# A two-layer mixture-of-experts block: experts one by one in blocks of 32 rows over four column groups, instead of pairs in blocks of 64

## The chip, the cores and the metric

The kernel runs on one core of a Trainium2 chip. The metric is the device time of one execution in microseconds, lower is better. Times before and after are medians of several runs; the profile is of one execution.

## The reference, cut to what matters

The reference computes two transformer layers in float32. A layer has a mixer (layer 0: grouped attention beside an mLSTM; layer 1: differential attention beside latent attention), a residual, and a mixture of experts. Layer 0's mixture sees 1280 tokens (256 of context), layer 1's 1024, of 1024 numbers each. There are 32 experts with an inner width of 512; each token takes its best two of one group of eight.

```python
def moe(tokens, w_router, b_router, w1, w3, w2):
    scores = jax.nn.sigmoid(tokens @ w_router)
    ...  # best group by its two best biased scores, then the two best experts e_idx in it
    gate = scores at e_idx, divided by their sum
    ...  # assignments sorted by expert
    def expert_block(args):
        xb, e = args
        return (jax.nn.silu(xb @ w1[e]) * (xb @ w3[e])) @ w2[e]
    return einsum('tk,tkd->td', gate, y[dest_assign])
```

An expert has 3 x 512 x 1024 weights, 6.29 MB; all 32 of a layer are 201 MB, read once a layer. With 2560 and 2048 assignments an expert has 80 and 64 rows in the mean, between 10 and 196.

## The kernel before, in words

The program runs stage by stage, each a block in which five engines work on their own queues and meet by semaphores: modulation, the even projection, mLSTM, even attention, output mix, then `ffn` for layer 0, then `odd_front`, `odd_attend`, a mix, and `ffn` for layer 1 with `combine` at its end.

`ffn` opens one block that holds `route` and `experts`. In `route` (L2225) VectorE picks experts for all tokens, counts them, sorts the experts by count (`perm`), and builds a table of rounds and a place for each assignment. From the places come a one-hot `low` (row in a block) and `high` (block), and TensorE multiplies them into `list`: for each round, the token of each of 128 rows (L2339). Beside it TensorE makes six chunks of later modulation vectors (four in layer 0, two in layer 1; L128, 32 columns of weights at each of four column groups, L135 turns them).

`experts` (L2557) takes the sorted experts in pairs, the larger beside the smaller. A round serves one pair: rows 0 to 63 are 64 tokens of the one, rows 64 to 127 of the other, and a pair has as many rounds as the larger needs. Each matmul has 64 columns of weights (tokens) and 512 or 256 moving columns (the expert's matrix), so the array works as two column groups side by side, one for each expert. In a round TensorE does gate (L2668, 8 x 2 of 512), up in two halves (L2680, 2 x 8 x 2 of 256), and down (L2699, 4 x 2 x 2 of 512), every float32 matmul in two passes; between them it turns the hidden rows (L2644) and the next round's x (L2638). ScalarE does tanh of the gate, copies half of x and half of y, and issues the store of 128 rows of y (L2743); VectorE does the products and the other halves; GpSimd gathers the next round's 128 token rows (L2611) once x is turned. The gather and the store have one buffer each.

Weights come through a ring of 20 slots of 1 MB (`R.w`). A pair has 12 chunks: four of w1, four of w3, four of w2, each by two DMAs of 512 KB on SP's queue (L2554), with runs of 2 KB for w1 and w3 and of 4 KB for w2. A slot is free when the last round of its pair has used it; SP waits for `w_used` in the order of chunks.

`odd_attend` has 48 units, in each tile of 128 queries four differential ones (two halves of 64 rows of keys side by side, one job) and two latent ones (whole array, two jobs). For unit n+2 TensorE makes three chunks of scores (L2075), one ahead of each of the first three turns of unit n (L2088), each followed by a group of value products of unit n-1 (L2101). The scores have two PSUM buffers, which VectorE empties.

Of the kernel before, what the change touches and what calls it, by code (L numbers as in the profile page):

```python
# [21 lines left out]
F32 = mybir.dt.float32  # L22
# [7 lines left out]
P = 128  # L30
# [25 lines left out]
NPAIR = NE // 2  # L56
MAXB = 2 * T // HALF + NPAIR - 1
LISTW = MAXB + 1
RING = 20
WORK = 3 * 1024 + 3 * 512 + 96  # L60
PER_PAIR = 12
# [272 lines left out]
def even_project(nc, g, A, L):  # L334
# [5 lines left out]
    with nc.cleanup_on_exit():  # L340
# [31 lines left out]
        with nc.Block() as block:  # L372
# [9 lines left out]
            @block.gpsimd  # L382
            def _(pool):

                pool.memset(zeros[:, :], 0.0).then_inc(zeroed, 1)
                pool.wait_ge(zeroed, 1)
                pool.wait_ge(L.w_in[2], 16)
                rows = g.y_dram.rearrange("(b p) d -> p b d", p=P)
                for half in range(2):
                    pool.dma_start(rows[:, :, half * 512:(half + 1) * 512],  # L390
                                   zeros[:, :].unsqueeze(1).to_broadcast([P, MAXB, 512])).then_inc(filled, 16)
                pool.wait_ge(filled, 32)
# [1625 lines left out]
def odd_attend(nc, g, A, L):  # L2018
# [20 lines left out]
    with nc.cleanup_on_exit():  # L2039
# [13 lines left out]
        with nc.Block() as block:  # L2053
# [8 lines left out]
            def _(pe):  # L2062
# [162 lines left out]
def route(nc, g, A, layer, R, nt, block):  # L2225
# [4 lines left out]
    PIECE = 5  # L2230
# [15 lines left out]
    col_i = sb("col_i", 2, I32)  # L2246
    rounds, first, index = sb("rounds", NPAIR), sb("first", NPAIR), sb("index", NPAIR)
    half, base = sb("half", NE), sb("base", NE)
    place, place_i, lo, hi = sb("place", 2 * nt), sb("place_i", 2 * nt, I32), sb("lo", 2 * nt, I32), sb("hi", 2 * nt, I32)
    lo_f, hi_f = sb("lo_f", 2 * nt), sb("hi_f", 2 * nt)  # L2250
    rank_f, sixty_f = sb("rank_f", 2 * nt), sb("sixty_f", 2 * nt)
    tok, row_no = sb("tok", nt), sb("row_no", P)
    low, high = R.work[:, 0:2 * nt * P], R.work[:, 2 * nt * P:2 * nt * (P + LISTW)]
# [13 lines left out]
    ada_mm, ada_row, ada_turned = s("ada_mm"), s("ada_row"), s("ada_turned")  # L2267
# [9 lines left out]
    def halves(ap):  # L2277
        return ap[:, :].rearrange("p (n h) -> p n h", h=2)

    @block.gpsimd  # L2280
    def _(pool):
        for ap, pattern, base_at, step in ((down[:, :], [[-1, PER]], PER, 0), (index[:, :], [[1, NPAIR]], 0, 0), (number[:, :], [[1, NE]], 0, 0),
                                           (halves(half), [[0, NPAIR], [HALF, 2]], 0, 0), (tok[:, :], [[P, nt]], 0, 1), (row_no[:, :], [[1, P]], 0, 0)):
# [11 lines left out]
    def _(sp):  # L2295
# [4 lines left out]
        for pair in range(2):  # L2300
            e = experts_of(sp, R, pair)
            for q in range(pair * PER_PAIR, min((pair + 1) * PER_PAIR, RING)):
                if q >= HELD and q % 2 == 0:
                    sp.wait_ge(ada_mm, (q - HELD) // 2 + 1)
                load_chunk(sp, A, layer, R, e, pair, q - pair * PER_PAIR)

    @block.tensor
    def _(pe):
# [26 lines left out]

        for a in range(2 * nt):
            if a % PIECE == 0:
                pe.wait_ge(low_in, a // PIECE + 1)
            mm = pe.matmul(ps_l[:, 0:LISTW], low[:, a * P:(a + 1) * P], high[:, a * LISTW:(a + 1) * LISTW], start=a == 0, stop=a == 2 * nt - 1)  # L2339
# [7 lines left out]
    def _(dve):  # L2347
# [3 lines left out]
        dve.memset(ones_e[:, :], 1.0).then_inc(*c.up())  # L2351
        dve.tensor_tensor(te(sel), R.scores[:, 0:nt, :], g.bc["b_router"].unsqueeze(1).to_broadcast([P, nt, NE]), ALU.add).then_inc(*c.up())
        dve.wait_ge(consts, 6)
# [29 lines left out]
        for k, one in enumerate((one1, one2)):  # L2383
# [9 lines left out]
        E_, rk, hf, tw, up_, at, wrap = (col[0:NE, k:k + 1] for k in range(7))  # L2393
# [10 lines left out]
        dve.tensor_copy(col_i[0:NE, 0:1], rk).then_inc(*c.up())  # L2404
        own()
        dve.tensor_scalar(col_i[0:NE, 1:2], col_i[0:NE, 0:1], 1, None, ALU.bitwise_and).then_inc(*c.up())
        own()
        dve.tensor_copy(hf, col_i[0:NE, 1:2]).then_inc(*c.up())
        own()
        dve.tensor_tensor(tw, rk, hf, ALU.subtract).then_inc(*c.up())  # L2410
        own()
        dve.tensor_scalar(up_, tw, -2.0, float(2 * NE - 2), ALU.mult, ALU.add).then_inc(*c.up())
        dve.tensor_scalar(at, tw, 2.0, None, ALU.mult).then_inc(*c.up())
        own()
        dve.tensor_tensor(at, at, up_, ALU.min).then_inc(*c.up())
        own()
        dve.tensor_tensor(at, at, hf, ALU.add).then_inc(*c.up())
        own()
        dve.tensor_scalar(wrap, at, float(NE - 2), -float(NE), ALU.is_ge, ALU.mult).then_inc(*c.up())
        own()  # L2420
        dve.scalar_tensor_tensor(out=at, in0=at, scalar=2.0, in1=wrap, op0=ALU.add, op1=ALU.add).then_inc(*c.up())
# [17 lines left out]
        dve.tensor_scalar(units_i[:, :], units[:, :], float(HALF - 1), None, ALU.add).then_inc(*c.up())  # L2439
        own()  # L2440
        dve.tensor_scalar(units_i[:, :], units_i[:, :], 6, None, ALU.logical_shift_right).then_inc(*c.up())
# [3 lines left out]
        dve.tensor_reduce(rounds[:, :], halves(units), AX.X, ALU.max).then_inc(*c.up())  # L2445
        own()
        dve.tensor_scalar(rounds[:, :], rounds[:, :], 1.0, None, ALU.max).then_inc(*c.up())
        own()
        dve.tensor_tensor_scan(ends[:, 0:NPAIR], ones_e[:, 0:NPAIR], rounds[:, :], 0.0, ALU.mult, ALU.add).then_inc(*c.up())
        own()  # L2450
        dve.tensor_tensor(first[:, :], ends[:, 0:NPAIR], rounds[:, :], ALU.subtract).then_inc(*c.up())
        own()

        dve.scalar_tensor_tensor(out=halves(base), in0=first[:, :].unsqueeze(2).to_broadcast([P, NPAIR, 2]),
                                 scalar=float(P), in1=halves(half), op0=ALU.mult, op1=ALU.add).then_inc(*c.up())
# [22 lines left out]
        dve.scalar_tensor_tensor(out=te(key), in0=ps_d[:, 0:NE].unsqueeze(1).to_broadcast([P, nt, NE]), scalar=2048.0, in1=te(key),  # L2478
                                 op0=ALU.mult, op1=ALU.add).then_inc(*c.up())
# [524 lines left out]
```

## Time and profile before

| | us |
|---|---|
| median of 3 runs (lowest, highest) | 3474.26 (3468.27, 3481.40) |
| profiled execution, its own time | 3469.84 |
| its span | 3467.7 |
| expert stage of layer 0 | 1188 to 1838 |
| odd attention | 2203 to 2601 |
| expert stage of layer 1 | 2814 to 3418 |

Over the span TensorE is busy for 3178.3 us (92%), VectorE for 1439.1 (41%), ScalarE for 838.6 (24%), and DMA moves 195 GB/s in the mean. The two expert stages are 36% of the span. In the page a busy share is a mean over stages with different limits, so a stage is read by itself: its stretch for who is busy, its timeline for the period of a round, its DMA issues for sizes and times to landing. A matmul's shape is given as rows x columns of weights, then the moving tile. Matmul durations overlap, so the price of one is the distance between starts.

### The profile page before, as it was taken

How to read it: one execution, taken by the hardware profiler on the slowest of the kernel's cores; microseconds unless marked ns; L12 is line 12 of the kernel's file. 1: busy time of each engine (PE TensorE's matmuls, PEld its weight loads, DVE VectorE, ACT ScalarE, POOL GpSimd, SP SyncE). 2: the span in 40 equal slices, each digit the busy share in tenths (PEclk: the TensorE clock that was granted, in tenths of full speed). 3: DMA queues.
4: the chain of work that ended last, by engine and by line, in shares of the span. 5: the costliest groups of instructions: out<-in, count | busy, mean ns of one | idle time of the engine just before them, and what ended most of it. 6: DMA issues, size and time to landing. Idle time of an engine off the chain costs nothing. (4 is left out here: it accounts for less than half of the span.)

```text
span 3467.7 us, 48134 instructions
## 1 busy us (share of the span) xinstructions
PE 3178.3 (92%) x17203; PEld 1747.7 (50%) x17203; DVE 1439.1 (41%) x4218; ACT 838.6 (24%) x1611; POOL 260.5 (8%) x324
## 2 busy tenths in 40 slices
PE   7999976899999799999996999899999879999993
PEld 4666635655555444444443455477775434444431
DVE  2334356655564411111113788666656431111113
ACT  1111123466511000000002434456551100000001
POOL 0000005300140000000000000000002000000001
PEclk8999978999999699999998999999999879999997
DMA  9700085200231979999954221100003297899998
GB/s 345 289 24 24 13 315 151 64 1 1 54 131 73 339 274 397 398 397 398 357 212 175 79 79 67 67 1 1 1 1 135 84 351 271 313 397 397 397 398 330
DMA packets 283173, 676.22 MB, mean 195 GB/s; under 512 B 24004, under 2 KB 36468, under 8 KB 282996
## 3 DMA queue, kind: packets, MB, share of 16 engines
q1 hardware_dynamic: 253748, 564.31, 44.0%
q0 software_dynamic: 20176, 76.55, 6.0%
q10 hardware_dynamic: 9072, 33.03, 2.4%
q8 instruction: 106, 1.74, 0.2%
q14 instruction: 71, 0.58, 0.0%
HBM read 579.32 MB, written 94.50 MB: 194 GB/s over the span
## 5 line engine op out<-in xcount | busy, mean ns | idle before, releaser
L2680 PE MATMUL ps_u<-w_ring,work 128*64 128x256 f32 x3392 | 394.2, 385 | 8.4 <-DMA w_ring<-in_w 8.4
L2699 PE MATMUL ps_y<-w_ring,work 128*64 128x512 f32 x1696 | 399.0, 602 | 0.0
L2668 PE MATMUL ps_g<-w_ring,work 128*64 128x512 f32 x1696 | 378.5, 598 | 5.7 <-DMA w_ring<-in_w 5.3
L2680 PEld LDWEIGHTS ps_u<-w_ring,work 128*64 128x64 f32 x3392 | 241.0, 138 | 161.0 <-issue 41.9
L1705 PE MATMUL of_ps_r<-of_w,cat 128*128 128x512 f32 (+1 forms) x608 | 258.5, 582 | 3.0 <-ACT cat L1788 3.0
L423 PE MATMUL ps_r<-w,hT 128*128 128x512 f32 (+1 forms) x640 | 249.6, 546 | 1.5 <-ACT hT L482 1.5
L2668 PEld LDWEIGHTS ps_g<-w_ring,work 128*64 128x64 f32 x1696 | 123.0, 138 | 250.7 <-issue 245.0
L2699 PEld LDWEIGHTS ps_y<-w_ring,work 128*64 128x64 f32 x1696 | 107.6, 136 | 178.1 <-issue 178.1
L2758 DVE SCALAR_TENSOR_TENSOR work<-work,ps_g 128x512 f32<-128x512 f32 x53 | 36.5, 688 | 367.2 <-ACT work L2736 367.2
L1432 PE MATMUL mo_ps_o<-mo_w,mo_cT 128*128 128x512 f32 x416 | 185.2, 597 | 0.4 <-DVE mo_f L1540 0.4
L2159 DVE TENSOR_SCALAR_CACHE_REDUCE oa_sx<-oa_ps_s 128x512 f32<-128x512 f32 (+1 forms) x288 | 160.2, 598 | 54.2 <-PE oa_ps_s L2075 53.1
L1705 PEld LDWEIGHTS of_ps_r<-of_w,cat 128*128 128x128 f32 x608 | 115.9, 194 | 127.7 <-issue 124.0
L423 PEld LDWEIGHTS ps_r<-w,hT 128*128 128x128 f32 x640 | 120.3, 192 | 114.5 <-issue 107.1
L434 PEld LDWEIGHTS ps_ab<-hT,w 128*128 128x128 f32 x1280 | 144.5, 192 | 4.8 <-issue 4.8
L434 PE MATMUL ps_ab<-hT,w 128*128 128x128 f32 x1280 | 144.5, 275 | 0.0
L2728 ACT COPY work<-ps_x 128x512 f32<-128x512 f32 x55 | 32.2, 586 | 434.6 <-PE ps_x L2638 434.6
L2128 ACT ACTIVATE oa_sx<-oa_sx,oa_mins 128x1280 f32<-128x1280 f32 x96 | 130.8, 1363 | 25.3 <-DVE oa_mins L2165 25.3
L2765 DVE COPY work<-ps_t 128x256 f32<-128x256 f32 x106 | 45.1, 425 | 216.4 <-PE ps_t L2644 216.4
L2136 ACT COPY oa_pT<-oa_ps_t 128x512 f32<-128x512 f32 (+1 forms) x192 | 97.1, 515 | 139.0 <-PE oa_ps_t L2088 138.2
L2763 DVE SCALAR_TENSOR_TENSOR work<-work,ps_u 128x256 f32<-128x256 f32 x106 | 44.7, 421 | 205.2 <-PE ps_u L2680 205.2
L1432 PEld LDWEIGHTS mo_ps_o<-mo_w,mo_cT 128*128 128x128 f32 x416 | 79.0, 192 | 97.8 <-issue 96.3
L2736 ACT ACTIVATE work<-ps_g 128x512 f32<-128x512 f32 x53 | 31.6, 597 | 383.9 <-PE ps_g L2668 383.9
(506 smaller groups left out, 4312.1 us busy)
## 6 DMA issues: line engine op xcount, KB each, us to landing
w_ring<-in_w SPq DMA_DIRECT2D x768, 512.0 KB
y_dram<-zeros POOLq DMA_DIRECT2D x2, 14080.0 KB, 66.0
y_dram<-work ACTq DMA_DIRECT2D x53, 512.0 KB, 6.3
ml_staging<-in_w_ada SPq DMA_DIRECT2D x9, 2048.0 KB
w_ring<-in_w_ada SPq DMA_DIRECT2D x6, 2048.0 KB, 13.4
ml_spare<-in_w_ada SPq DMA_DIRECT2D x5, 2048.0 KB
ml_arena<-ml_rows SPq DMA_DIRECT2D x40, 256.0 KB, 4.3
f_dram<-mo_f SPq DMA_DIRECT2D x18, 512.0 KB, 2.8
```

Of the source, the lines that this page charges most:

```text
L423: mm = pe.matmul(ps_r[:, n, 0:cols[1] - cols[0]], hT[:, h, k, :], w[:, k, cols[0]:cols[1]], start=k == 0, stop=k == KD - 1)
L434: mm = pe.matmul(ps_ab[:, h, half, (cc % 4) * P:(cc % 4) * P + P], w[:, k, Z0 + cc * P:Z0 + (cc + 1) * P], hT[:, h, k, :], start=k == 0, s ...
L1432: mm = pe.matmul(ps_o[:, half * 512:(half + 1) * 512], row, w[:, k, half * 512:(half + 1) * 512], start=k == 0, stop=k == KD - 1)
L1705: mm = pe.matmul(ps_r[:, bank[m], 0:b - a], hT[:, n % 2, k, :], w[:, k, a:b], start=k == 0, stop=k == KD - 1)
L2128: act.activation(sx[:, n % 3, part, :], sx[:, n % 3, part, :], ACT.Exp, scale=-1.0, bias=mins[:, n % 3, part, 3:4], accum_out=sums[:, n % ...
L2136: act.copy(pT[:, J % 3, kts[0] * P:(kts[-1] + 1) * P], ps_t[:, (NG_ * J + gi) % 2, 0:len(kts) * P]).then_inc(t_out, 1)
L2159: dve.tensor_scalar(sx[:, n % 3, part, a:b], ps_s[:, k % 2, part, 0:b - a], -SCALE[units[n][1]], BIG, ALU.mult, ALU.min, accum_out=mins[:, ...
L2668: mm = pe.matmul(ps_g[rows, :], xT[:, k, rows], weight(k // 2)[:, h, (k % 2) * DE:(k % 2 + 1) * DE], start=k == 0, stop=k == KD - 1)
L2680: mm = pe.matmul(ps_u[rows, f, 0:256], xT[:, k, rows], weight(4 + k // 2)[:, h, at:at + 256], start=k == 0, stop=k == KD - 1)
L2699: mm = pe.matmul(ps_y[rows, half, :], hT[:, k, rows], weight(8 + k)[:, h, half * 512:(half + 1) * 512], start=k == 0, stop=k == 3)
L2763: dve.scalar_tensor_tensor(out=hr[:, cols], in0=hr[:, cols], scalar=0.5, in1=ps_u[:, f, 0:256], op0=ALU.mult, op1=ALU.mult).then_inc(h_rea ...
L2765: dve.tensor_copy(hT[:, 2 * f:2 * f + 2, :], ps_t[:, f * 256:(f + 1) * 256].rearrange("p (k t) -> p k t", t=P)).then_inc(hT_ready, 1)
```

## The change

- Experts are taken one by one, smallest and largest in turn. A block is 32 rows of one expert, with at least two blocks for each. The 128 partitions hold four quarters of the columns for the same 32 rows: column group n computes gate and up for columns 128n to 128n+127 of the 512 (one matmul of 256 moving columns, half w1, half w3), and y for columns 256n to 256n+255.
- x is gathered as 128 pieces of 1 KB (32 rows in four quarters), four blocks ahead; GpSimd copies a piece to `xs`, from which TensorE turns it.
- down of a block is done one block later, after up of the next. Nothing waits on two halves any more: one tanh, one pair of products, one copy each of x, h and y.
- y of a block is stored as 32 rows of 4 KB from 128 partitions of 1 KB, by ScalarE's queue.
- An expert has six chunks of 1 MB: four with both w1 and w3, two of w2. All runs are 4 KB.
- `route` drops the pairing of neighbours, makes lists of 149 columns instead of 56 (layer 0) and multiplies them at four column groups.
- In `odd_attend` chunks 0 and 1 of the scores are made together ahead of the first turn, chunk 2 ahead of the third.

```diff
-MAXB = 2 * T // HALF + NPAIR - 1
-LISTW = MAXB + 1
+UNIT = 32
+MAXB = 2 * T // UNIT + 2 * NE - 3
+AHEAD = 4
+LISTW = MAXB + 2 * AHEAD
...
 # odd_attend, TensorE
-                        if at < NC and n + 2 < N:
-                            scores(n + 2, at)
+                        if n + 2 < N:
+                            for ci in ((0, 1), (), (2,))[at] if at < 3 else ():
+                                scores(n + 2, ci)
...
 # route
+        dve.tensor_scalar(rounds[:, :], units[:, :], 2.0, None, ALU.max).then_inc(*c.up())
...
-            mm = pe.matmul(ps_l[:, 0:LISTW], low[:, a * P:(a + 1) * P], high[:, a * LISTW:(a + 1) * LISTW], start=a == 0, stop=a == 2 * nt - 1)
+            for q in range(P // UNIT):
+                mm = pe.matmul(ps_l[q * UNIT:(q + 1) * UNIT, 0:LISTW], low[:, a, :], high[:, a * LISTW:(a + 1) * LISTW], start=a == 0, stop=a == 2 * nt - 1)
...
 # load_chunk
+        if c < 4:
+            src = A[("w1", "w3")[h]][layer, bass.ds(e, 1), c * 256:(c + 1) * 256, :].rearrange("o (p k) n -> p (o k n)", p=P)
...
 # experts, GpSimd
+                pool.wait_ge(gathered[at], i * 16 + 16)
+                pool.wait_ge(x_turned, i * AHEAD + (at + 1))
+                pool.sem_inc(xs_free, 1)
+                pool.tensor_copy(xs, xg[:, at * 256:(at + 1) * 256]).then_inc(x_ready, 1)
...
 # experts, TensorE
+        def up(u, gb):
+
+            pe.wait_ge(x_out, gb + 1)
+            pe.wait_ge(h_ready, gb + 1)
+            for c in range(4):
+                take(u, c)
+                w = R.w[:, (u * CHUNKS + c) % RING, :, :]
+                for kk in range(2):
+                    for n in range(QU):
+                        rows = slice(n * UNIT, (n + 1) * UNIT)
+                        at = kk * DE + n * P
+                        mm = pe.matmul(ps_h[rows, :], xT[:, kk, c * UNIT:(c + 1) * UNIT], w[:, :, at:at + P], start=c == 0 and kk == 0, stop=c == 3 and kk == 1)
...
+        def down(u, now):
+
+            pe.wait_ge(y_out, now)
+            pe.wait_ge(hT_ready, now)
+            for i in range(2):
+                take(u, 4 + i)
...
+            if u:
+                up(u, start)
+                turn_h(start)
+                turn_x(start + 1)
+                down(u - 1, start)
+            with pe.Fori(0, more) as b:
+                gb = inside(start + b + 1, 1, MAXB - 1)
+                up(u, gb)
+                turn_h(gb)
+                turn_x(gb + 1)
+                down(u, gb)
...
 # experts, ScalarE
+        def store(now):
+            act.wait_ge(y_done, now)
+            act.wait_ge(y_st, now * 16)
+            act.copy(y, ps_y).then_inc(y_out, 1)
+            act.wait_ge(y_out, now + 1)
+            act.dma_start(R.y_dram[bass.ds(now * UNIT + -UNIT, UNIT), :].rearrange("t (n d) -> n t d", n=QU), y).then_inc(y_st, 16)
...
+        with act.Fori(1, total) as gb:
+            gate(gb)
+            copy_x(gb + 1)
+            store(gb)
...
 # experts, VectorE
+        with dve.Fori(1, total) as gb:
+            copy_h(gb)
+            hidden(gb)
```

## Rows read from the trace of the kernel before

**Rows 1.** Stretches: us, PE, PEld, DVE, ACT, POOL busy, clock, DMA, GB/s.

```profile
1188.00:1838.00 650.00, 649.91 (x3920) 282.87 (x3920) 105.27 (x196) 49.53 (x84) 32.30 (x56) 1.00 0.90 340
...
2817.00:3100.00 283.00, 282.38 (x1696) 122.47 (x1694) 45.20 (x84) 21.23 (x36) 13.84 (x24) 1.00 0.88 333
3100.00:3418.00 318.00, 304.87 (x1800) 130.73 (x1796) 48.27 (x90) 22.45 (x39) 13.84 (x24) 0.97 1.04 398
```

**Rows 2.** Timeline, ScalarE, one round: start, us, engine, line.

```profile
1497.57 0.60 ACT L2736 ACTIVATE work<-ps_g 128x512 f32<-128x512 f32 x1 [7.04 <-PE ps_g L2668]
...
1513.10 0.59 ACT L2740 COPY work<-ps_y 128x512 f32<-128x512 f32 x1 [6.94 <-PE ps_y L2699]
1514.88 0.34 ACTq L2743 DMA_DIRECT2D y_dram<-work  x1
1520.73 0.60 ACT L2736 ACTIVATE work<-ps_g 128x512 f32<-128x512 f32 x1 [7.04 <-PE ps_g L2668]
```

**Rows 3.** Timeline, TensorE and ScalarE, ends of layer 1's expert stage.

```profile
2814.15 9.51 PE L2668 MATMUL ps_g<-w_ring,work 128*64 128x512 f32 x32
...
3417.97 0.59 ACT L2740 COPY work<-ps_y 128x512 f32<-128x512 f32 x1 [7.04 <-PE ps_y L2699]
```

**Rows 4.** Timeline, weight loads and matmuls at four and two column groups.

```profile
812.21 1.04 PE L1140 MATMUL ea_ps_t<-consts_sb,ea_inv 128*64 128x128 f32 x16
...
1163.82 0.12 PEld L128 LDWEIGHTS ps_g<-w_ring,cs 128*32 128x32 f32 x4 [0.45 <-issue]
1164.25 0.12 PEld L128 LDWEIGHTS ps_g<-w_ring,cs 128*32 128x32 f32 x4 [0.31 <-issue]
```

**Rows 5.** Timeline of the turn of h; a 128-column copy in the groups.

```profile
1507.34 0.44 PE L2644 MATMUL ps_t<-consts_sb,work 128*128 128x128 f32 x2
...
1507.81 0.42 DVE L2765 COPY work<-ps_t 128x256 f32<-128x256 f32 x1 [2.39 <-PE ps_t L2644]
...
L556 DVE COPY qk<-ps_r 128x128 f32<-128x128 f32 x10 | 2.9, 292 | 61.6 <-PE ps_r L423 61.6
```

**Rows 6.** Timeline, TensorE, entry of layer 0's first round.

```profile
1186.66 1.12 PE L2638 MATMUL ps_x<-consts_sb,work 128*128 128x128 f32 x4 [0.68 <-ACT work L2728]
1188.04 1.12 PE L2668 MATMUL ps_g<-w_ring,work 128*64 128x512 f32 x2 [0.27 <-issue]
```

**Rows 7.** DMA: page's queue and issue; issue at 1260; queues, 1518.3 to 1520.6.

```profile
q10 hardware_dynamic: 9072, 33.03, 2.4%
...
y_dram<-work ACTq DMA_DIRECT2D x53, 512.0 KB, 6.3
...
y_dram<-work ACTq DMA_DIRECT2D x1, 512.0 KB, 2.6
...
q10 hardware_dynamic: 140, 0.51, 54.7%
q1 hardware_dynamic: 212, 0.42, 46.8%
```

**Rows 8.** DMA packets from 1.5 to 4.4 us.

```profile
DMA packets 260, 0.09 MB, mean 31 GB/s; under 512 B 84, under 2 KB 260, under 8 KB 260
```

**Rows 9.** Timeline, routing of layer 0: one-hot, list matmuls.

```profile
1165.23 1.33 DVE L2509 TENSOR_TENSOR work<-rt_row_no,rt_hi_f 128x1120 f32<-128x1120 f32 x1
...
1168.83 7.36 PE L2339 MATMUL ps_l<-work 128*128 128x56 f32 x40 [1.67 <-DVE work L2516]
```

**Rows 10.** Timeline, TensorE: even attention, then odd.

```profile
799.20 1.99 PE L1119 MATMUL ea_ps_s<-kT,qT 64*128 64x512 f32 x8
801.12 0.44 PE L1131 MATMUL ea_ps_t<-consts_sb,ea_sx 128*128 128x128 f32 x2
...
2411.98 1.13 PE L2075 MATMUL oa_ps_s<-kcT,qcT 64*128 64x512 f32 x4
2413.04 0.66 PE L2088 MATMUL oa_ps_t<-consts_sb,oa_sx 128*128 128x128 f32 x4
```

**Rows 11.** Stretch with TensorE busy three quarters of the time.

```profile
470.00:530.00 60.00, 45.57 (x289) 20.39 (x293) 41.98 (x51) 14.94 (x21) 0.00 (x0) 0.79 0.98 375
```

More of the change, by code:

```diff
@@ L2245, in route @@
     spread, spread2, col = sb("spread", P), sb("spread2", P), sb("col", 16)
[L2246 to L2249, printed above, removed]
+    rounds, first, base = sb("rounds", NE), sb("first", NE), sb("base", NE)
+    place, lo, hi = sb("place", 2 * nt), sb("lo", 2 * nt, I32), sb("hi", 2 * nt, I32)
     lo_f, hi_f = sb("lo_f", 2 * nt), sb("hi_f", 2 * nt)
-    rank_f, sixty_f = sb("rank_f", 2 * nt), sb("sixty_f", 2 * nt)
-    tok, row_no = sb("tok", nt), sb("row_no", P)
-    low, high = R.work[:, 0:2 * nt * P], R.work[:, 2 * nt * P:2 * nt * (P + LISTW)]
+    tok, row_no, quarter = sb("tok", nt), sb("row_no", LISTW), sb("quarter", 1)
+    low = R.work[:, 0:2 * nt * UNIT].rearrange("p (a b) -> p a b", b=UNIT)
+    high = R.work[:, LOWS:LOWS + 2 * nt * LISTW]
     ps_a = R.ps_u[:, 0, :]
@@ L2575, in total_rounds, with inside, span_of @@
+    y_done, y_out, y_st = s("y_done"), s("y_out"), s("y_st")
     def total_rounds(eng):
-        return eng.value_load(R.table[0:1, NPAIR:NPAIR + 1], min_val=NPAIR, max_val=MAXB)
+        return eng.value_load(R.table[0:1, NE:NE + 1], min_val=2 * NE, max_val=MAXB)
+    def inside(v, low, high):
+        return nc.s_assert_within(v, low, high, skip_runtime_bounds_check_because="MAXB rounds at most, two at least for an expert")
+    def span_of(eng, u):
+        entry = eng.value_load(R.table[0:1, u:u + 1], min_val=1, max_val=64 * 256 - 1)
+        return inside(entry // 64, 0, MAXB - 2 * NE) + 2 * u, inside(entry % 64, 1, T // UNIT)
@@ L2578, in _ @@
     @block.sync
     def _(sp):
-        def last_round(pair):
-            entry = sp.value_load(R.table[0:1, pair:pair + 1], min_val=0, max_val=32 * 64 - 1)
-            last = entry // 32 + entry % 32 + pair
-            return nc.s_assert_within(last, 0, MAXB - 1, skip_runtime_bounds_check_because="MAXB rounds at most")
-        for pair in range(1, NPAIR):
-            e = experts_of(sp, R, pair)
-            for c in range(PER_PAIR):
-                q = pair * PER_PAIR + c
+        for u in range(3, NE):
+            e = expert_of(sp, R, u)
+            for c in range(CHUNKS):
+                q = u * CHUNKS + c
@@ L2599, in _ @@
+                if chunk == 0 or (of, chunk) == (0, 0):
+                    start, more = span_of(sp, of)
+                    last = start + more
+                sp.wait_ge(w_used, last * CHUNKS + (2, 3, 4, 5, 12, 13)[chunk])
+                load_chunk(sp, A, layer, R, e, u, c)
         if layer:
-            sp.wait_ge(w_used, last * PER_PAIR + (R.x_chunks[-1] + 2))
+            start, more = span_of(sp, NE - 3)
+            sp.wait_ge(w_used, (start + more) * CHUNKS + 3)
             for n in range(NTL):
@@ L2712, in _ @@
+        pe.wait_ge(R.listed, 1)
+        turn_x(0)
         pe.wait_ge(R.ada_done, 1)
         pe.wait_ge(R.tabled, 1)
-        for pair in range(NPAIR):
-            entry = pe.value_load(R.table[0:1, pair:pair + 1], min_val=0, max_val=32 * 64 - 1)
-            start = nc.s_assert_within(entry // 32, 0, MAXB - NPAIR, skip_runtime_bounds_check_because="MAXB rounds at most, one each for the pairs") + pair
-            rounds = nc.s_assert_within(entry % 32 + 1, 1, 32, skip_runtime_bounds_check_because="each pair has a round")
-            with pe.Fori(0, rounds) as b:
-                round_of(pair, nc.s_assert_within(start + b, 0, MAXB - 1, skip_runtime_bounds_check_because="MAXB rounds at most"))
+        up(0, 0)
@@ new lines, in _ @@
+        turn_x(1)
+        pe.sem_inc(w_used, 2)
+        for u in range(NE):
+            start, more = span_of(pe, u)
+            if u:
[9 more added lines that the diff above has]
+                down(u, gb)
+        total = total_rounds(pe)
@@ L2721, in _ @@
+        turn_h(total)
+        down(NE - 1, total)
+        pe.sem_inc(x_turned, AHEAD)
     @block.scalar
```

333 lines of the change are left out of this document (116 added, 217 removed).

## Prediction

> **What bounds the kernel now.** I read the stretches first [rows 1]: in layer 0's expert stage (1188 to 1838 us) TensorE is busy for all 650 us at a granted clock of 1.00, while DMA moves 340 GB/s against 398 in a stretch where it is full (3100 to 3418). So layer 0 is bound by TensorE and its weights come early; layer 1 is bound by TensorE until about 3100 and then runs beside full DMA. The timeline of ScalarE gives the price of a round: the tanh of two successive rounds start at 1497.57 and 1520.73, 23.16 us apart [rows 2]. Layer 0 has 28 rounds, 648 us; layer 1 has 25, and lasts from its first gate matmul at 2814.15 to the last copy of y at 3417.97, 604 us [rows 3], which is 579 of rounds and 25 of waits for weights. The counts per expert, from the router of the reference on its inputs, give the same 28 and 25 when sorted neighbours are paired and the larger of each pair is rounded up to 64.
>
> **What changes in the work.** By the same counts, blocks of 32 rows with at least two for an expert are 98 in layer 0 and 89 in layer 1. A round was 48 units of 512 columns at two column groups; a block is 48 matmuls of 256 columns at four groups.
>
> *Matmuls.* With 32 columns of weights, four matmuls of 512 start together and the next four 0.43 us later (1163.82, 1164.25) [rows 4]; 256 columns are half of that, 0.215. A float32 matmul is two such passes, so up is 16 quads and down 8: 24 x 0.215 = 5.2 us. That asks for one matmul every 54 ns. The nearest row is a burst of 16 on two groups, 1.04 us with the last one's own 0.27 in it, 51 ns each [rows 4], so I take 5.2. The Trainium skill, TensorE: Matmul & The Clock Gate, "Step-by-step: what each phase is for", names about 62 ns per MATMUL where the sequencer decodes in microcode; the burst is faster than that, so the trace disagrees, and by the rule a block would cost 96 x 8 ns = 0.8 us more.
>
> *Hand-over inside a block.* After up, PE turns h (one transpose), turns x (two), and down waits for VectorE's copy. Before, VectorE started 0.47 us after the first of two transposes (1507.34, 1507.81), so 0.36 after a single one; the copy of 128 columns is 0.29 [rows 5]; with 0.2 for changing the array's mode and waking, 0.85 us of no matmul. The x transposes (now of every second column) hide in it; bounds 0.6 to 1.1.
>
> *Between blocks.* The sequencer takes the branch, the registers, and for an expert its table entry. Now a round's long matmuls hide all of it. The one place that shows it is the first round: from the last group of transposes at 1186.66 to the first gate matmul at 1188.04, 1.4 us [rows 6], with 0.7 of transposes in it. So it is 0 to 1.4 per block, and a queue of short matmuls hides less than before; I take 0.5. TensorE's price of a block is then 5.2 + 0.85 + 0.5 = 6.5 us (5.8 to 7.7). 98 x 6.5 = 637 against 648, and 89 x 6.5 = 579, with some 6 us of waits for weights 585, against 604. Were TensorE the bound, the two layers would give back 11 + 19 = 30 us.
>
> *Weights.* The bytes are the same; runs of 2 KB become 4 KB. At 398 GB/s [rows 1] an expert's 6.29 MB take 15.8 us, and a 4 KB packet on one of 16 engines 0.165. 32 x 15.8 = 506 us a layer, under both sums.
>
> *The store of y, the step that decides.* A store of 128 rows of 4 KB lands 6.3 us after its issue in the median and 2.6 us where the weight queue is empty [rows 7]. An engine has 8 of its packets, 1.3 us of its own; so 1.3 are fixed in the empty case. Under load, 2.3 us hold 140 of its packets and 212 of the weights' [rows 7], near nine and thirteen for each engine: the store's packets take turns with others, so 8 take 2.2 us and 4.1 are fixed. Now the destination is written as "n t d": 4 quarters outermost, then 32 rows, then 1 KB. How a transfer is spread is seen in the first loads: rows of 96, 8, 8, 16, 16, 24 and 8, 176 packets, end with 84 packets of completion, not 7 x 16 = 112 [rows 8]; 84 is 16 + 8 + 8 + 16 + 16 + 12 + 8, the largest divisor of the count up to 16. If the outermost count of the new store, 4, is taken so, all of it runs on 4 engines, 32 packets each. A 1 KB packet costs between 0.04 (by bytes) and 0.165; I take 0.05, near the bytes. Under load it takes turns with 0.165 of weights: 4.1 + 32 x 0.215 = 11.0 us; empty 1.3 + 1.6 = 2.9. The Trainium skill, DMA: Bandwidth & Descriptors, "Why a DMA increments its semaphore by 16 and not by 1", says just that: the count of engines is the largest up to 16 that divides the slowest dimension of both sides. On its rule the sum below stands; the rows only show it for loads whose outermost count is that of the partitions.
>
> The copy of y waits for the store before it, on ScalarE, with the issue behind it, and then gate and copy of x of the next block queue there. A turn of this chain is the landing plus 0.7 (a shorter copy than the 0.59 of 1513.10, and the issue [rows 2]): 11.7 us under load, 3.6 without. For each expert 15.8 us of weights pass, in which 15.8 / 11.7 = 1.35 stores land. Layer 0 has 3.06 blocks an expert; the other 1.71 cost 3.6 where the chain is catching up and 6.5 where TensorE sets the pace: 22.0 to 26.9, the middle 24.4, x 32 = 782 us (704 to 861), +134. Layer 1 has 2.78: 20.9 to 25.1, 23.0, 736 us (669 to 803), +132. One buffer of y and the work between allow some catching up but not all, hence the middle.
>
> *Routing.* The one-hot `high` grows from 20 x 56 to 20 x 149 columns: two steps of 1.33 us (the first is in [rows 9]) become 3.4 each, the low half shrinks from 2560 to 640 columns, some 18 small steps go, and the 40 list matmuls of 7.36 us [rows 9] become 160 in 40 quads of 149 columns, 5 us at the higher clock and 10 at the lower. Four gathers instead of one stand before the first x. Together +3.5 us a layer (0 to +7), +7.
>
> *Other queues.* GpSimd per block: index copy, gather, and a copy of x, about 3 us in 6.5, hidden, four blocks ahead. SP waits in the same order of chunks; the second matrix frees its slots one block later, hidden by a ring of 3.3 experts in layer 0. The tail of the last block is 1 us longer and its y 2 us sooner: -1. Fewer zeros are written, beside other work: 0.
>
> *Odd scores.* In the unit of two 64-row halves a chunk between full-array work takes 1.06 us (2411.98 to 2413.04), two are 2.12; in the even attention two chunks together take 1.92 (799.20 to 801.12) [rows 10]. With one entry and exit of the mode less, 0.15, a unit saves 0.35; 31 such units: -11 us (0 to -11, as TensorE hardly idles there). Latent units use the whole array: 0.
>
> **Sum.** On the profiled run's 3469.8 us: +134 + 132 + 7 - 1 - 11 = +261, 3731; the median of the runs is 4.4 above it, so 3735. I write 3730. Own range 3590 (chain lows) to 3880 (highs).
>
> **Rivals.** (1) The store is spread over all 16 engines. It lands in 4.1 + 8 x 0.215 = 5.8 us under load, the turn is 6.5, no longer than a block; TensorE bounds, and the sum is -30 + 7 - 1 - 11 = -35: 3440. For it: each store so far has all 16 engines (9072 packets of its queue [rows 7] are 63 stores of 128 and 16 completions). It decides from a landing of 5.8 us downward; above, the chain is the bound. (2) The store is spread, but the block costs more between matmuls: 62 ns a matmul or 1.1 us between blocks, 7.1 us: 187 x 0.6 = +112, 3550; the queue before never had such short work for long. (3) As forecast, and the clock falls: with TensorE busy for three quarters (470 to 530 us) the granted clock was 0.79 [rows 11]; waits of 5 us in half the blocks might do that, matmuls then cost a fourth more, 1.3 us in 187 blocks at the most: +100 on top, 3830 or more. (4) That the blocks don't get fewer is excluded by the counts: 3136 rows of matmul against 3584 in layer 0.
>
> **Chances.** Forecast 0.47, (1) 0.34, (2) 0.13, (3) 0.06. (1) lies within 40 us of its sum: 0.27 faster, 0.07 the same. (2) 0.02 faster, 0.03 the same, 0.08 slower. So 0.29 faster by over 0.5% (17 us, about what a measurement of this kernel tells from none), 0.10 within, 0.61 slower. The range 3420 to 3880 leaves out the better third of (1) and the top of the forecast and of (3).
>
> **What would show it.** In the profile after: y stores landing near 11 us under load and 3 without, ScalarE idle before the copy of y for a DMA, TensorE idle before down for the copy of y; SP idle. A landing under 6 us shows the forecast's main step wrong; then the distance of successive tanhs tells the block's price, 6.5 by mine. Odd attention should end 11 us sooner than its start moves.

## The result, and the profile after

The changed kernel takes 3724.15 us (median of 4 runs, 3711.61 to 3725.38); the kernel before, run beside it, 3471.35. The ratio is 1.0715, with an interval of 1.0682 to 1.0748. The profiled execution took 3711.61 us, 241.8 more than the one before.

The page's queue of ScalarE, its costliest groups and its issue of y (no landing is given for it):

```profile
q10 hardware_dynamic: 26124, 29.76, 2.4%
...
L2623 PE MATMUL ps_g<-w_ring,work 128*32 128x256 f32 x11968 | 715.3, 392 | 5.7 <-issue 4.3
L2650 PE MATMUL ps_y<-w_ring,work 128*32 128x256 f32 x5984 | 443.0, 446 | 276.4 <-ACT work L2697 255.3
...
L2697 ACT COPY work<-ps_y 128x256 f32<-128x256 f32 x187 | 69.6, 372 | 963.9 <-DMA y_dram<-work 891.4
...
y_dram<-work ACTq DMA_DIRECT2D x187, 128.0 KB
```

ScalarE sat idle for 891 us before its copies of y until the y store before had landed, and TensorE for 255 us before down until that copy was made. The store's queue has 26124 packets. Ten other stores of 144 make 1440; the other 24684 are 187 stores of 132, so 128 of data and 4 of completion. Before, 9072 was 63 stores of 144 [rows 7]. One store is now on 4 engines. The Trainium skill, DMA: Bandwidth & Descriptors, "Why a DMA increments its semaphore by 16 and not by 1", takes the largest number up to 16 that divides the slowest dimension of both sides; with 4 quarters outermost the trace agrees. With the weights gone, the last store of layer 0 (issued at 1960.97) shows its packets alone:

```profile
q10 hardware_dynamic: 132, 0.13, 12.4%
```

That is the stretch 1960.97 to 1964.50: 12.4% of 16 engines for 3.53 us is 7.0 us of packet time, or 1.75 us on each of four; the store is done after 2.95 us.

One turn of the chain on ScalarE, early in layer 0's expert stage (start, duration, then what the engine waited for before it):

```profile
1207.74 0.37 ACT L2697 COPY work<-ps_y 128x256 f32<-128x256 f32 x1 [7.23 <-DMA y_dram<-work]
1208.31 0.57 ACTq L2699 DMA_DIRECT2D y_dram<-work  x1
1209.29 0.28 ACT L2692 ACTIVATE work<-ps_g 128x128 f32<-128x128 f32 x1 [1.18 <-issue]
1209.46 0.37 ACT L2687 COPY work<-ps_x 128x256 f32<-128x256 f32 x1
1218.95 0.37 ACT L2697 COPY work<-ps_y 128x256 f32<-128x256 f32 x1 [9.12 <-DMA y_dram<-work]
```

The store is issued at 1208.31, and the copy that waits for it starts at 1218.95, 10.6 us later. A turn is 11.2 us. The trace of DMA packets divides the 10.6 us: the first packet of this store starts 3.9 us after the issue, and its packets then take 6.1 us, beside the weights'. In layer 0's stage a 1 KB packet of y takes 46 ns in the median and a 4 KB packet of weights 159 ns, so 32 turns of one of each would be 6.6 us. The turn of 11.2 us is to be compared with the 23.16 us of a round of up to 128 rows before [rows 2], in which a landing of 6.3 never showed; a block has 32 rows.

At the end of the stage, with the last weights loaded:

```profile
1943.98 0.37 ACT L2697 COPY work<-ps_y 128x256 f32<-128x256 f32 x1 [1.85 <-PE ps_y L2650]
...
1950.06 0.37 ACT L2697 COPY work<-ps_y 128x256 f32<-128x256 f32 x1 [1.85 <-PE ps_y L2650]
...
1956.68 0.56 ACTq L2699 DMA_DIRECT2D y_dram<-work  x1
1960.42 0.37 ACT L2697 COPY work<-ps_y 128x256 f32<-128x256 f32 x1 [3.91 <-DMA y_dram<-work]
```

1943.98 to 1950.06 is 6.08 us, with nothing waiting for a store. The store issued at 1956.68 landed within 3.7 us. The same stretch on TensorE gives the price of a block:

```profile
1913.26 3.66 PE L2623 MATMUL ps_g<-w_ring,work 128*32 128x256 f32 x64
1916.85 0.33 PE L2631 MATMUL ps_t<-consts_sb,work 128*128 128x128 f32 x1
1917.02 0.40 PE L2637 MATMUL ps_x<-consts_sb,work 128*128 128x128 f32 x2
1917.61 1.93 PE L2650 MATMUL ps_y<-w_ring,work 128*32 128x256 f32 x32 [0.19 <-issue]
1919.33 1.03 PE L2623 MATMUL ps_g<-w_ring,work 128*32 128x256 f32 x13
```

From up to up it is 6.07 us: 3.59 to the first transpose, 0.76 to down, 1.72 to the next up. The 32 matmuls of down take 54 ns each up to the start of the next up, and the 64 of up 56 ns each, so there is no gap between blocks that the starts could show.

Stretches (us; busy us of PE, PEld, DVE, ACT, POOL, each with its count; granted clock, DMA share, GB/s):

```profile
1188.00:1893.00 705.00, 571.24 (x8698) 347.54 (x8690) 72.75 (x264) 83.92 (x264) 136.58 (x264) 0.91 0.80 296
2947.00:3590.00 643.00, 519.21 (x7880) 314.44 (x7872) 65.90 (x238) 75.12 (x237) 122.76 (x239) 0.91 0.82 309
1907.50:1950.00 42.50, 41.15 (x701) 27.71 (x697) 5.41 (x21) 7.13 (x21) 10.40 (x21) 1.00 0.14 42
```

Against TensorE busy all the time, a clock of 1.00 and 340 GB/s before [rows 1], layer 0 now has TensorE busy for 81% at 0.91 with 296 GB/s. Neither TensorE nor the 16 DMA engines together are full, which fits a chain of waits. In 1907 to 1950, with no store late, TensorE is busy for 97% at 1.00, the level of 2.4 GHz.

Where the stages start and end (first up of layer 0, the stage after it, odd scores, last odd values, first up and last copy of y of layer 1):

```profile
1183.19 5.55 PE L2623 MATMUL ps_g<-w_ring,work 128*32 128x256 f32 x64 [0.61 <-issue]
...
1968.70 3.54 PE L1292 MATMUL of_ps_a<-consts_sb,mod 128*128 128x128 f32 x15 [10.08 <-PEq L2797]
...
2325.67 4.67 PE L2078 MATMUL oa_ps_s<-kcT,qcT 64*128 64x512 f32 x12 [2.10 <-PEq L1591]
...
2716.58 2.40 PE L2104 MATMUL oa_ps_o<-vc,oa_pT 128*128 128x128 f32 x20
...
2932.82 6.34 PE L2623 MATMUL ps_g<-w_ring,work 128*32 128x256 f32 x64 [0.62 <-issue]
...
3657.29 0.37 ACT L2697 COPY work<-ps_y 128x256 f32<-128x256 f32 x1 [3.71 <-DMA y_dram<-work]
```

| | before | after | difference |
|---|---|---|---|
| up to GpSimd's first constant of layer 0's routing (1138.23 and 1132.47) | 1138.2 | 1132.5 | -5.8 |
| from there to the first up (gate before) | 49.8 | 50.7 | +0.9 |
| expert stage of layer 0, to the last copy of y | 649.2 | 777.2 | +128.0 |
| from there to the next stage | 5.9 | 8.3 | +2.4 |
| odd front | 360.4 | 357.0 | -3.4 |
| odd attention | 397.7 | 393.3 | -4.4 |
| mix and routing of layer 1 | 212.9 | 213.8 | +1.0 |
| expert stage of layer 1 | 603.8 | 724.5 | +120.7 |
| from the last copy of y to the end | 49.7 | 52.5 | +2.8 |

The nine add up to 242, the difference of the spans. The first row is work that the change doesn't touch, and so is most of the odd front, which lies between 357.0 and 363.5 in the runs below: a few us of such rows are the noise of single profiles.

### The profile page after: what moved, and what is told of

Read it like the earlier page. It is cut to its first block and busy times, and to the rows that moved or that the text cites. A ratio compares the mean times of both kernels' runs of the same rounds, so it can differ in the third digit from the quotient of the medians.

```text
span 3709.8 us, 74708 instructions
## 1 busy us (share of the span) xinstructions
PE 3135.2 (85%) x28500; PEld 1947.2 (52%) x28500; DVE 1394.7 (38%) x4376; ACT 919.9 (25%) x2013; POOL 502.1 (14%) x802
## 3 DMA queue, kind: packets, MB, share of 16 engines
q10 hardware_dynamic: 26124, 29.76, 2.4%
## 5 line engine op out<-in xcount | busy, mean ns | idle before, releaser
L2623 PE MATMUL ps_g<-w_ring,work 128*32 128x256 f32 x11968 | 715.3, 392 | 5.7 <-issue 4.3
L2650 PE MATMUL ps_y<-w_ring,work 128*32 128x256 f32 x5984 | 443.0, 446 | 276.4 <-ACT work L2697 255.3
L2623 PEld LDWEIGHTS ps_g<-w_ring,work 128*32 128x32 f32 x11968 | 453.6, 114 | 249.8 <-issue 55.9
L2650 PEld LDWEIGHTS ps_y<-w_ring,work 128*32 128x32 f32 x5984 | 219.2, 124 | 428.4 <-ACT work L2697 272.0
L2727 DVE COPY work<-ps_t 128x128 f32<-128x128 f32 x187 | 54.5, 291 | 946.1 <-PE ps_t L2631 946.1
L2697 ACT COPY work<-ps_y 128x256 f32<-128x256 f32 x187 | 69.6, 372 | 963.9 <-DMA y_dram<-work 891.4
L2583 POOL DMA_INDIRECT work<-f_dram,ex_idx x200 | 194.2, 971 | 157.4 <-POOL ex_idx L2580 155.8
L2597 POOL COPY work<-work 128x256 f32<-128x256 f32 x192 | 76.6, 399 | 1020.7 <-PE ps_x L2637 785.3
L2721 DVE SCALAR_TENSOR_TENSOR work<-work,ps_g 128x128 f32<-128x128 f32 x187 | 52.9, 283 | 403.5 <-ACT work L2692 399.2
L2140 ACT COPY oa_pT<-oa_ps_t 128x512 f32<-128x512 f32 (+1 forms) x192 | 96.4, 512 | 97.3 <-PE oa_ps_t L2091 96.7
L2091 PE MATMUL oa_ps_t<-consts_sb,oa_sx 128*128 128x128 f32 x640 | 102.9, 280 | 5.9 <-ACT oa_pT L2140 4.9
## 6 DMA issues: line engine op xcount, KB each, us to landing
y_dram<-work ACTq DMA_DIRECT2D x187, 128.0 KB
```

The costliest lines, as they stand in the source:

```text
L2091: mm = pe.transpose(ps_t[:, group % 2, at * P:(at + 1) * P], sx[:, n % 3, m, kt * P:(kt + 1) * P], g.ident)
L2140: act.copy(pT[:, J % 3, kts[0] * P:(kts[-1] + 1) * P], ps_t[:, (NG_ * J + gi) % 2, 0:len(kts) * P]).then_inc(t_out, 1)
L2583: pool.indirect_dma_start(out=xg[:, at * 256:(at + 1) * 256], out_offset=None, in_=R.f_dram.rearrange("t (q d) -> (t q) d", q=QU), in_offs ...
L2597: pool.tensor_copy(xs, xg[:, at * 256:(at + 1) * 256]).then_inc(x_ready, 1)
L2623: mm = pe.matmul(ps_h[rows, :], xT[:, kk, c * UNIT:(c + 1) * UNIT], w[:, :, at:at + P], start=c == 0 and kk == 0, stop=c == 3 and kk == 1)
L2650: mm = pe.matmul(ps_y[n * UNIT:(n + 1) * UNIT, :], hT[:, k * UNIT:(k + 1) * UNIT], w[:, kk, n * 256:(n + 1) * 256], start=k == 0, stop=k == 3)
```

## The experiments

The theory is the prediction's: y is stored by 4 engines, each landing takes 11 us under load, and with one buffer the landing is a block's time. The rivals: the block itself is dear for TensorE; packets of 1 KB are slow under load wherever they go; or only the wait counts and not the four engines.

### e1_store16: 16 engines, one buffer

```diff
-  act.dma_start(R.y_dram[rows of the block].rearrange("t (n d) -> n t d", n=QU), y)
+  act.dma_start(R.y_dram[rows of the block].rearrange("t (n d) -> (t n) d", n=QU), y)
```

> The store of a block's y goes to 128 consecutive rows of 1 KB in place of 32 rows by 4 quarters: the same 128 packets of 1 KB, one issue, but the outermost count of the destination is 128 and no longer 4 (the readers are unchanged, so the quarters of y reach them in a wrong order: the layout of y is what is changed in the computation). Theory A (forecast: the store is confined to 4 engines, and its landing is what each block waits for): completions per store 16 instead of 4, landing about 6 us under load, ScalarE no longer waits for the store before its copy of y, a block takes the 6.08 us that it takes in the undisturbed stretch after 1907 us of the changed kernel; the expert stages fall from 777 and 725 us to 600-625 and 545-580, the time to 3390 us (3350 to 3440). Rival B (rival 2 of the prediction, the block costs TensorE 7.1 us whatever the store does): 3550 or more. Rival C (1 KB packets are slow under load wherever they go): landing stays above 10 us and the time near 3710.

This kernel leaves out the right order of y: the readers find its quarters in wrong places, and layer 1 works on other numbers. It still makes 98 and 89 blocks, so the amount of work compared is the same. That holds for e6_store16_two and e8_store16_twice too.

Measured: 3455.8 us, 0.9939 of the kernel before (0.9917 to 0.9961). The page's queue, copy of y and issue of y (last number: median landing):

```profile
q10 hardware_dynamic: 28368, 29.77, 2.4%
...
L2697 ACT COPY work<-ps_y 128x256 f32<-128x256 f32 x187 | 69.6, 372 | 785.3 <-DMA y_dram<-work 731.0
...
y_dram<-work ACTq DMA_DIRECT2D x187, 128.0 KB, 6.1
```

28368 packets are 1440 and 187 times 144, with 16 completions a store. The same 1 KB packets of data in the same number, and 268 us are gone; the stages are 646.3 and 597.1 us. That ends rival C, and B with it (3550). But it isn't 3390, and lies outside the range of 3350 to 3440 that I gave. ScalarE still waits 731 us for stores, and its timeline shows why:

```profile
1507.54 0.37 ACT L2697 COPY work<-ps_y 128x256 f32<-128x256 f32 x1 [6.01 <-DMA y_dram<-work]
1508.09 0.34 ACTq L2699 DMA_DIRECT2D y_dram<-work  x1
...
1515.62 0.37 ACT L2697 COPY work<-ps_y 128x256 f32<-128x256 f32 x1 [6.26 <-DMA y_dram<-work]
```

Issued at 1508.09, landed by 1515.62: 7.5 us, and a turn of 8.1. The median landing of 6.1 with 0.7 around it is 6.8, over a block's 6.08, and 646.3 / 98 is 6.6. My expectation had priced the blocks by TensorE although the landing still set them.

### e2_two_y: 4 engines, two buffers

```diff
-  act.wait_ge(y_st, now * 16)                # one buffer: the store before
+  act.wait_ge(y_st[parity], ...)             # two: the store before last
```

(ScalarE's loop takes two blocks a turn; the odd block at its end is written out for the number of blocks of these inputs.)

> Two buffers for y in turn, each with a semaphore of its own; the store itself is as in the changed kernel, with 4 as its outermost count. The copy of y waits for the store before last. Theory A (4 engines, of which latency is the larger part): a turn of the chain spans two blocks; each engine still needs 32 x 0.215 = 6.9 us per store under load, a little over a block's 6.08, so the stages fall to 610-680 and 560-640 and the time to 3450 us (3380 to 3560). Theory A' (the 4 engines are filled by the stores and the weights' share on them, so that the landing grows as stores overlap): landing rises to 14 us or more under load and the time stays above 3560. Rival (only the latency counts, not where the packets go): as with 16 engines, 3390.

Measured: 3472.6 us, ratio 0.9999 (0.9986 to 1.0011); stages 628.4 and 624.4. Theory A's range holds it, A' and the rival fall. ScalarE still waits for stores, 215 and 131 us in the two stages, and where it does, its copy starts 12.0 us in the median after the store before last was issued; but TensorE waits only 4.0 and 1.7 us for that copy. In layer 1 TensorE now waits for weights (the wait's sum, times, longest), and the weights come slowly (the two expert stages; the last number is GB/s):

```profile
PE ps_g L2626 <- DMA w_ring<-in_w: 46.7, 24, 2.7
```

```profile
1200.00:1750.00 550.00, 519.16 (x8566) 342.85 (x8568) 70.75 (x261) 84.83 (x261) 135.07 (x261) 0.99 0.95 356
2870.00:3300.00 430.00, 393.08 (x6348) 252.92 (x6343) 51.36 (x192) 63.35 (x193) 99.56 (x193) 0.96 0.93 348
```

### e6_store16_two: 16 engines, two buffers

The edit is e1's and e2's together.

> The store of e1_store16 (one transfer to 128 consecutive rows of 1 KB, 16 engines; the readers get the quarters in a wrong order) with the two buffers of e2_two_y. Theory A (in e1_store16 the landing of 6.1 us plus 0.7 still is the turn of the chain, 6.6 us a block, and with that off the path TensorE's 6.08 us set the pace): stages 600 and 577 as in e4_four_two, time 3400 us (3385 to 3415); ScalarE waits for no store. Rival (e1_store16's 6.6 us a block are TensorE's or the weights' price and e4_four_two gains from its four small transfers): 3450.

Measured: 3397.1 us, ratio 0.9781 (0.9763 to 0.9798); stages 599.5 and 574.4; ScalarE waits for no store. The wait for weights in layer 1, and the same stretches:

```profile
PE ps_g L2626 <- DMA w_ring<-in_w: 18.4, 12, 2.1
```

```profile
1200.00:1750.00 550.00, 532.64 (x8953) 362.58 (x8945) 69.74 (x272) 92.28 (x272) 139.73 (x270) 1.00 0.98 382
2870.00:3300.00 430.00, 404.90 (x6695) 270.54 (x6685) 52.06 (x203) 68.87 (x204) 104.14 (x203) 0.98 1.00 391
```

This separates the two costs of the store. With one buffer, from 4 engines to 16 the stages lose 131 and 127 us. With two buffers, where latency can hide, 4 engines still cost 29 and 50 us against 16: weights at 348 GB/s in place of 391, and TensorE's wait for them 46.7 us in place of 18.4 in layer 1 and 16.8 in place of none in layer 0. In the trace the weights have one completion for 8 packets of 4 KB, 16 for a load of 128, so each load is on all 16 engines. That it is as late as the busiest four make it is my reading; the trace doesn't name the engine of a packet. And with 16 engines the second buffer is worth 47 and 23 us.

### e7_two_y_twice and e8_store16_twice: the store doubled

```diff
   act.dma_start(R.y_dram[...], y).then_inc(y_st, 16)
+  act.dma_start(R.y_more[...], y).then_inc(y_st, 16)
```

> e2_two_y with every store of y done twice, the second to a table that nothing reads: the load on the 4 engines is doubled. Theory A (what holds e2_two_y is that 4 of the 16 engines carry an expert's weights and all of its stores: 15.8 us plus 32 packets of about 0.042 us for each store, 2.92 stores an expert): 15.8 + 3.9 = 19.7 us an expert in e2_two_y, and 15.8 + 7.8 = 23.6 with the double, so stages of 755 (740 to 830) each and a time of 3730 us (3690 to 3870), weights late at TensorE. Rival (latency of one store in two blocks sets the pace, not the engines' load): another 1 to 2 us of landing in a turn of two blocks, 3500 to 3560.

Measured (two runs, as for e8_store16_twice): 3792.0 us, ratio 1.0913 (1.0886 to 1.0941); stages 802.7 and 774.9. The copy of y:

```profile
L2702 ACT COPY work<-ps_y 128x256 f32<-128x256 f32 x187 | 69.6, 372 | 857.2 <-DMA y_more<-work 737.1
```

> e6_store16_two with every store of y done twice, the second to a table that nothing reads: the same bytes and the same packets as in e7_two_y_twice, over 16 engines. Theory A: an engine gets 16 packets a block instead of 64; 15.8 + 2.92 x 16 x 0.042 = 17.8 us an expert is still under TensorE's 18.7 (layer 0) and at its 17 in layer 1: layer 0 unchanged at 600, layer 1 577 to 600, time 3415 us (3395 to 3450). Rival (it is the number of packets or bytes, wherever they go, that slows the weights): as slow as e7_two_y_twice.

Measured: 3411.0 us, ratio 0.9817 (0.9797 to 0.9836); stages 598.6 and 590.9. The same added bytes and data packets cost 319 us on 4 engines and 14 on 16. So what costs is that the stores are on four engines, not the bytes, the data packets or the second issue. One part of e7's expectation was wrong: I had weights late at TensorE, and what is late is the second store, 737 us of ScalarE's idle time. Where its copy waits, it starts about 20 us in the median after the first of the two stores was issued, in place of 12.0 in e2_two_y, and TensorE waits 262 us for it and for no weights. These 319 us are thus again mainly a landing that isn't hidden. How the four engines share themselves between the two queues, these runs don't settle.

### e3_four_stores and e4_four_two: spread with the layout kept

```diff
-  act.dma_start(y_dram[block's rows].rearrange("t (n d) -> n t d", n=QU), y).then_inc(y_st, 16)
+  for n in range(QU):
+      act.dma_start(y_dram[block's rows, n * 256:(n + 1) * 256], y[n * UNIT:(n + 1) * UNIT, :]).then_inc(y_st, 16)
```

> A block's y is stored by four transfers, one per column group, each of 32 rows of 1 KB, one buffer as before. Each has 32 as its outermost count, so 16 engines, but there are four issues of 0.55 us on ScalarE. Theory A: landing of the last some 6 us after its issue, 1.7 us after the first issue: a turn of the chain is 0.7 + 1.7 + 5.8 = 8.2 us under load, against 11.7: stages of 640-700 and 590-650, time 3510 us (3430 to 3590). Rival (fixed costs per transfer add up on the queue, 4 of 2 us): no better than 3700.

Measured: 3530.2 us, ratio 1.0155 (1.0124 to 1.0186); stages 675.2 and 631.1, as expected. Queue and copy of y:

```profile
q10 hardware_dynamic: 37344, 29.80, 2.6%
...
L2697 ACT COPY work<-ps_y 128x256 f32<-128x256 f32 x187 | 69.7, 373 | 602.7 <-DMA y_dram<-work 559.8
```

37344 packets are 1440 and 748 times 48: 32 of data and 16 of completion, so all engines. ScalarE's waits for stores fall from 891 to 560 us.

> Both: four transfers per block and two buffers of y. Theory A: the landing is off the path; ScalarE's work per block (0.28 + 0.37 + 0.37 + 4 issues of 0.55 = 3.2 us) stays under the 6.08 us of a block, but the gate may come 0.5 us late: 6.1 to 6.6 us a block; stages 600-650 and 550-600, time 3400 us (3350 to 3470), faster than the kernel before by 1 to 3%. Rival: four issues a block on ScalarE's queue set the pace (over 7 us a block): 3550.

Measured: 3399.8 us, ratio 0.9780 (0.9757 to 0.9804): faster than both kernels, with the computation unchanged. Stages 599.7 and 577.0. One block on ScalarE, then the two stretches:

```profile
1504.06 0.37 ACT L2702 COPY work<-ps_y 128x256 f32<-128x256 f32 x1 [1.85 <-PE ps_y L2653]
1504.64 1.76 ACTq L2705 DMA_DIRECT2D y_dram<-work  x4
1507.51 0.28 ACT L2696 ACTIVATE work<-ps_g 128x128 f32<-128x128 f32 x1 [3.07 <-PE ps_g L2626]
1507.99 0.37 ACT L2691 COPY work<-ps_x 128x256 f32<-128x256 f32 x1 [0.20 <-PE ps_x L2640]
1510.13 0.37 ACT L2702 COPY work<-ps_y 128x256 f32<-128x256 f32 x1 [1.77 <-PE ps_y L2653]
1510.68 2.49 ACTq L2705 DMA_DIRECT2D y_dram<-work  x4
```

```profile
1200.00:1750.00 550.00, 532.46 (x8962) 362.45 (x8958) 70.01 (x270) 91.82 (x270) 139.71 (x270) 1.00 0.98 383
2870.00:3300.00 430.00, 404.29 (x6632) 267.54 (x6628) 52.17 (x201) 68.29 (x201) 103.99 (x201) 0.98 1.00 389
```

Copies of y are 6.07 us apart (1504.06, 1510.13), and the waits before them are for TensorE. The four issues take 1.76 to 2.49 us of the time between that copy and the next tanh, and cost nothing: e6, with one issue, differs by 2.7 us in the medians. TensorE's clock is back at 1.00 and 0.98. e4 also answers a rival to e1 and e6 that I hadn't named: there the store writes 128 KB in one piece, in the changed kernel 1 KB pieces 4 KB apart. e4 keeps those pieces and is as fast as e6, so where the pieces lie isn't what costs.

### e5_before_odd: the score chunks alone, on the kernel before

```diff
-  if at < NC and n + 2 < N:
-      scores(n + 2, at)
+  if n + 2 < N:
+      for ci in ((0, 1), (), (2,))[at] if at < 3 else ():
+          scores(n + 2, ci)
```

> The kernel before with one part of the change alone: in the odd attention the first two score chunks of a unit are issued together. The forecast gave it -11 us; the odd attention's stage in the changed kernel is 4.4 us shorter than before (397.7 to 393.3), though TensorE's score matmuls are 9.3 us less busy. Theory A (the saving is partly taken by waits on the softmax passes of ScalarE and VectorE): -3 to -5 us, ratio 0.9986. Theory B (forecast): -11, ratio 0.9968. Rival: the shorter stage is noise of one profile, ratio 1.000.

Measured: 3471.9 against 3474.5 us, ratio 0.9991 (0.9983 to 1.0000): a saving of 0 to 6 us. The odd attention takes 393.3 us, as in the changed kernel; in e4_four_two and e8_store16_twice, with the same edit, 396.8 us. Those two have a granted clock of 0.984 in this stage; all the others, the kernel before (397.7) included, have 0.994. At the same clock the stage is 4.4 us shorter in every profile with the edit. Stretches of the stage, then waits of VectorE and ScalarE in it, of the kernel before and of this one:

```profile
2203.50:2601.30 397.80, 389.88 (x2496) 279.22 (x2496) 251.91 (x847) 229.91 (x384) 0.00 (x0) 0.99 0.04 14
```

```profile
2211.20:2604.60 393.40, 383.12 (x2496) 282.11 (x2496) 249.12 (x847) 226.53 (x384) 0.00 (x0) 0.99 0.04 14
```

```profile
DVE oa_inv L2172 <- ACT oa_sx L2128: 65.6, 47, 3.0
```

```profile
DVE oa_inv L2173 <- ACT oa_sx L2129: 116.6, 47, 3.4
...
ACT oa_sx L2129 <- DVE oa_mins L2166: 66.1, 48, 7.0
```

The score matmuls that shrink are busy for 88.1 in place of 96.4 us and the others for 75.5 in place of 76.5, and TensorE's busy time in all falls by 6.8. Its idle time grows only from 7.9 to 10.3 us. VectorE waits 51 us longer for ScalarE's exponentials, but 54 us less for TensorE (53.1 to 17.7 for scores, 24.4 to 5.6 for values), so its waits don't account for the missing microseconds. Counted from each matmul's start to the next one's, the score matmuls that shrink give back 7.2 us (92.4 to 85.2) and the value products 2.4 (152.1 to 149.7), while the other scores and the turns of the probabilities take 5.1 more (69.1 to 70.5 and 83.9 to 87.6). The forecast's -11 us lies outside the interval; the rival, that nothing is saved, is at its very end, and only the profiles at one clock speak against it.

## Why the prediction was right, point by point

The forecast was 3730 us and the time is 3724.15. Its main step, a store on 4 engines that becomes each block's time, is shown: by 4 completions a store, by a landing of 10.6 us, and by e1_store16 with e4_four_two, which change the spread and keep the data packets. That the median came within 6 us is partly luck: terms cancel, as below, and the profiled run itself is 12.5 us under the median.

- **Landing under load**, 11.0 us forecast: 10.6 in the turn shown. Of the 77 stores that ScalarE waited for in layer 0, by the distance of its copies of y, a tenth took more than 11.1 us and a quarter more than 10.7, but half less than 8.2. In the turn shown the 4.1 us that I called fixed are 3.9 to the first packet, and the 32 packets, for which I had 6.9 us, take 6.1. **Landing without load**, 2.9 forecast: 2.95 by the packets of the last store (1.2 to the first packet, 1.7 of packets); the 3.7 above holds ScalarE's wait as well.
- **The turn**, 11.7 us forecast: 11.2, since the copy of y is 0.37 us.
- **How often.** I had 1.35 late landings an expert, 43 in layer 0, and the rest at 3.6 to 6.5 us. Counted by the copies of y, 32 blocks of layer 0 took over 10 us (367 us together), one an expert, and the other 65 took 6.1 in the mean. In layer 1 it is 35 (396 us) and 53 at 5.9. The count was too high and the mean of the others too low, and the two cancel, which is luck: 24.4 us an expert forecast, 24.3 measured; 782 against 777.2 us, and 736 against 724.5.
- **Price of a block on TensorE**, 6.5 us (5.8 to 7.7) forecast: 6.07. Matmuls 5.31 (5.2 forecast), the hand-over 0.76 (0.85), between blocks nothing where I had 0.5. 96 matmuls in 5.31 us are 55 ns each. The Trainium skill, TensorE: Matmul & The Clock Gate, "Step-by-step: what each phase is for", has about 62 ns for one, for a sequencer that decodes in microcode; by that figure, as an estimate, the matmuls alone would take 5.95 us. With the block as with the burst [rows 4] the trace lies under it. That doesn't make the page wrong, as the prediction has it: the page ties the figure to that way of decoding, and no run here shows which way this chip decodes.
- **Routing**, +3.5 us a layer forecast: +0.9 and +1.0. The two steps on `high` did grow, from 1.33 and 1.32 to 3.27 and 3.26 us, but the four pieces of `low` went from 3.03 to 0.82 and the list's matmuls only from 7.36 to 7.80, where I had allowed for the low clock.
- **Tail**, -1 forecast: +2.4 and +2.8. The four engines aren't the reason: from the end of the last down to the next stage it is 10.1 us here and 10.0 to 10.1 in e1_store16, e4_four_two and e6_store16_two, against 5.2 before, and the last packet of y ends 4.8 us before the next stage here and 8.1 us before it in e6_store16_two. What takes these 5 us more at the end of the stage stays open.
- **Odd scores**, -11 forecast: -4.4 in the profile, 0 to -6 by e5_before_odd. "TensorE hardly idles there" is right (7.9 us before, 10.3 after). The term that failed is the 0.35 us that a unit was to save: its score matmuls give back 7.2 us in 31 units, 0.23 each, and of that 2.8 us are lost again among TensorE's other matmuls and waits. Why is not settled.

The profiled run was forecast at 3731 us and took 3711.6. What the sum had too high are 6 and 11 us of the stages, 5 of the routing and 9.2 of rows that the change doesn't touch; what it had too low are 6 us of tails and 7 of the odd scores.

**Rival 1** (all 16 engines, 3440 us) named the right alternative and two wrong prices. Its landing of 5.8 us is 6.1, and e1_store16 shows it as still the bound, 3456 us. With the landing hidden, e6_store16_two takes 3397: 98 x 6.07 is 595 of the 599.5 us of layer 0, where I had 637. **Rival 2** (7.1 us a block) is excluded: 6.07. **Rival 3**, the clock: it did fall, to 0.91 in both stages, but the +100 us didn't come: layer 0's stage lies 5 us under a sum without this term. As I read it, the copy waits for the store, and slower matmuls pass beside that wait. What the clock cost in the blocks with no late store wasn't measured by itself.

## What to carry to other kernels

Before splitting work into smaller blocks, list what was hidden in the long period: every store or gather whose landing exceeds the new, shorter period needs a second buffer, or it becomes the period. And look at the outermost count of a transfer whenever its layout changes: the number of completion packets in its queue tells on how many engines it runs, and a transfer on a few engines pays twice, by its own landing and by slowing every other transfer that needs those engines. The gain of the new expert stages was real, 74 us in e4_four_two, of which up to 6 may be the odd scores', but it only showed once both were mended. How much of it is due to the smaller blocks and how much to the later down isn't separated.

## What the runs showed of the hardware that I had not expected

- In the stage of layer 0 a 1 KB packet of the store took 46 ns and a 4 KB packet of weights 159 ns in the median, beside each other; a store of 32 packets on each of 4 engines needed 6.1 us for them under load and 1.7 without.
- A store on 4 of 16 engines, 128 KB every 6 us, lowers what the weights get even with its latency hidden: 348 GB/s against 391 in the same stretch of layer 1 (e2_two_y, e6_store16_two).
- Doubled, such a store cost 319 us on 4 engines and 14 us on 16.
- Matmuls of 256 columns at four column groups ran at 54 to 56 ns each with no gap at a loop's turn that the starts could show (1917.61 to 1919.33 for 32), though each turn has branches and register work. In e6_store16_two the middle half of layer 0's 97 distances between copies of y lies between 6.00 and 6.15 us.
- Four issues of 32 KB in place of one of 128 KB took 1.8 to 2.5 us of ScalarE's queue and, with the landing hidden, nothing measurable of the time.
